# Value matmuls on array quarters and a new order within the step; the mask as a minimum

**Trace summary.** One profiled execution on the slowest core, in us unless ns is written; L12 is line 12 of the kernel. 1 busy time (PEld: TensorE's weight loads), 2 busy tenths in 40 slices (PEclk: granted clock), 3 DMA queues, 4 the chain that ended last, 5 costly groups with the idle time before them and its releaser, 6 DMA issues.

```text
span 327.1 us, 6568 instructions; the slowest of 8 cores (324.9 to 327.1 us)
## 1 busy us (share of the span) xinstructions
PE 316.3 (97%) x2782; PEld 202.0 (62%) x2782; DVE 211.7 (65%) x323; ACT 189.6 (58%) x267; POOL 52.2 (16%) x49
## 2 busy tenths in 40 slices
PE   7999999999999999999999899999999999999991
PEld 3564648645757565568874687557867576874440
DVE  3567495447645555465378557559879998778076
ACT  4567484375444745654666838954777657664221
POOL 2000000000101110202110120241422232343203
PEclk9999999999999999999999999999999999999998
DMA  5899970245601042031232252021033521000003
GB/s 138 255 283 301 314 275 0 70 190 192 194 2 27 40 130 64 2 130 56 75 130 85 112 192 66 2 64 66 6 124 128 193 68 64 3 3 0 2 0 128
DMA packets 13566, 34.16 MB, mean 104 GB/s; under 512 B 1760, under 2 KB 6368, under 8 KB 13536
## 3 DMA queue, kind: packets, MB, share of 16 engines
q1 hardware_dynamic: 13536, 33.73, 32.7%
HBM read 32.68 MB, written 1.05 MB: 103 GB/s over the span
## 4 chain that ended last, share of the span: by engine, by line
PE 75%; DVE 15%; ACT 4%; issue 3%; DMA 1%; DVEq 0%; SPq 0%; ACTq 0%
PE proj L725 48%; PE arg L735 7%; DVE w_lo L1060 4%; PE arg L800 4%; PE arg L778 3%; PE proj L745 3%; PE o_acc L828 3%; DVE sp L1119 2%; PE arg L875 2%; PE o_acc L745 2%; PE sums L745 2%; PE sums L794 1%; DVE sp_lo L1096 1%; ACT wt_hi L977 1%; DMA raw<-in_w_blocks_dram 1%
## 5 line engine op out<-in xcount | busy, mean ns | idle before, releaser
L1292 POOL TENSOR_TENSOR wt_lo<-wt,wt_hi 128x640 f16<-128x640 f32 (+11 forms) x24 | 41.4, 1725 | 236.9 <-ACT wt_hi L977 236.9
L725 PE MATMUL proj<-xo_hi,w_hi 128*128 128x256 f16 (+1 forms) x192 | 53.3, 277 | 0.0
L725 PE MATMUL proj<-xo_lo,w_hi 128*128 128x256 f16 (+1 forms) x192 | 53.2, 277 | 0.0
L725 PE MATMUL proj<-xo_hi,w_lo 128*128 128x256 f16 (+1 forms) x192 | 53.2, 277 | 0.0
L725 PE MATMUL proj<-w_hi,xt_hi 128*128 128x256 f16 (+1 forms) x160 | 47.1, 294 | 0.0
L725 PE MATMUL proj<-w_lo,xt_hi 128*128 128x256 f16 (+1 forms) x160 | 47.0, 294 | 0.0
L725 PE MATMUL proj<-w_hi,xt_lo 128*128 128x256 f16 (+1 forms) x160 | 47.0, 294 | 0.0
L1083 DVE TENSOR_SCALAR sp<-arg 128x640 f32<-128x640 f32 (+11 forms) x24 | 21.9, 912 | 32.5 <-PE arg L778 32.3
L1060 DVE SCALAR_TENSOR_TENSOR w_lo<-raw,w_hi 128x1024 f16<-128x1024 f32 (+2 forms) x31 | 36.8, 1214 | 3.1 <-ACT w_hi L904 3.0
L725 PE MATMUL proj<-xt_hi,w_hi 128*128 128x512 f16 x96 | 36.5, 380 | 0.1
L725 PE MATMUL proj<-xt_lo,w_hi 128*128 128x512 f16 x96 | 36.4, 379 | 0.0
(11 more groups left out here) (149 smaller groups left out, 584.9 us busy)
## 6 DMA issues: line engine op xcount, KB each, us to landing
raw<-in_w_blocks_dram SPq DMA_DIRECT2D x20, 512.0 KB, 4.4
raw<-in_x_blocks_dram SPq DMA_DIRECT2D x8, 512.0 KB, 4.9
raw<-in_w_out_dram SPq DMA_DIRECT2D x8, 512.0 KB, 3.9
k_all<-in_w_blocks_dram SPq DMA_DIRECT2D x8, 192.0 KB, 7.3
raw<-in_x_own_dram SPq DMA_DIRECT2D x4, 288.0 KB, 6.4
k_all<-in_w_blocks_dram SPq DMA_DIRECT2D x2, 512.0 KB, 8.5
v_all<-in_w_blocks_dram SPq DMA_DIRECT2D x2, 512.0 KB, 10.7
k_all<-in_x_blocks_dram SPq DMA_DIRECT2D x2, 512.0 KB, 12.5
```

The lines of the kernel that those rows point to most:

```text
L725: last = mm(unit_banks[bank(u)][:, cols], lhs, rhs, start=start, stop=stop, skip_group_check=True)
L1292: nc.gpsimd.tensor_tensor(seen(wt_lo[:, n % 2, :], n), seen(wt[:, :], n), seen(wt_hi[:, n % 2, :], n), ALU.subtract).then_inc(wtl_done, 1)
```

**Timings so far.**

| | us |
|---|---|
| time, median of 2 runs (327.56 to 329.12) | 328.34 |
| profiled execution, its own time | 328.86 |
| its span, slowest core | 327.1 |
| PE busy | 316.3 (97%) |
| VectorE (DVE) busy | 211.7 (65%) |
| ScalarE (ACT) busy | 189.6 (58%) |
| GpSimd (POOL) busy | 52.2 (16%) |

**Computes.**

```python
proj = jnp.einsum('bsd,de->bse', h_res, w_in[layer])
b_c, c_c, h_c, z_c, q, k, v, z_a = jnp.split(proj, 8, axis=-1)
conv_out = jax.nn.silu(z_c) * _short_conv(b_c, c_c, h_c, conv_w[layer])
attn_out = jax.nn.silu(z_a) * _stick_breaking_attention(q, k, v)
mix = jnp.concatenate([conv_out, attn_out], axis=-1)
sub = jnp.einsum('bse,ed->bsd', mix, w_out[layer])
h_res = _layer_norm(DEEPNORM_ALPHA * h_res + sub, ln_gain[layer], ln_bias[layer])
...
# in _stick_breaking_attention, for each block of queries
z = jnp.einsum('bhqd,bhkd->bhqk', qb, kb)
neg_log_keep = jnp.where(strict, jax.nn.softplus(z), 0.0)
after = lax.cumsum(neg_log_keep, axis=3, reverse=True) - neg_log_keep
log_w = jax.nn.log_sigmoid(z) - after
w = jnp.where(strict, jnp.exp(log_w), 0.0)
outs.append(jnp.einsum('bhqk,bhkd->bhqd', w, vb))
```

**Modification.** The mask of future keys was a matmul of an identity times 8 with a tile of 0 and -60000, at the start of the accumulation of the scores. It is now a minimum on VectorE against a limit tile, in place on the 16 queries of each head that lie in the block of the keys, ahead of the clamp. The values' matmuls write 32 rows of the output instead of 64. A step does the triangle's matmuls, three early pieces (ten in step 10), the block sums, the values of step n - 1, the scores of step n + 2, and the rest of the pieces. The splits of x blocks 10, 9 and 8 come later in the order.

```diff
+MORE_EARLY = {step_of(0, SUB - 1) - 2: 7}
+EARLY = 3
 def early_count(n):
-    return (len(FILLS[n]) + 1) // 2
+    return min(len(FILLS[n]), EARLY + MORE_EARLY.get(n, 0))
...
-    -5: x(10),
-    -4: x(9),
-    -3: x(8),
+    -4: x(10),
+    -3: x(9, 8),
...
-                for parity in range(2):
-                    mm(seen_by(arg[n % 2][:, :], n, parity)[:, :, 0:RUN], root_id[:, :], future[:, 0:len(pairs), :],
-                       start=True, stop=False, skip_group_check=True)
...
-                                      c[rows_h, pair, first_query:OWN], start=False, stop=(i == 2),
+                                      c[rows_h, pair, first_query:OWN], start=(i == 0 and at == 0), stop=(i == 2),
...
+            def sums_of_block(n):
...
+                last.then_inc(sums_ready, 1)
...
-                        for parity in range(2):
-                            cols = slice(pair * PART + parity * HEAD_DIM, pair * PART + (parity + 1) * HEAD_DIM)
-                            last = mm(seen(o_acc[head_rows(parity), :], n)[:, at, :], a[:, b // SUB, b % SUB, cols],
+                        for quarter in range(PART // QUAD):
+                            parity, rows = quarter * QUAD // HEAD_DIM, slice(quarter * QUAD, (quarter + 1) * QUAD)
+                            cols = slice(pair * PART + rows.start, pair * PART + rows.stop)
+                            last = mm(seen(o_acc[rows, :], n)[:, at, :], a[:, b // SUB, b % SUB, cols],
                                       seen_by(c[:, n % 2, :], n, parity)[:, at, :],
                                       start=(n == 0 and i == 0 and at == 0), stop=(i == 2), skip_group_check=True)
...
                 sums_within(n)
                 for u, piece in FILLS[n][:early]:
                     unit_piece(u, piece)
+                if has_sums(n):
+                    sums_of_block(n)
+                if n >= 1:
+                    values(n - 1)
                 if n + 2 < NS:
                     scores(n + 2)
-                if n >= 1:
-                    values(n - 1)
                 for u, piece in FILLS[n][early:]:
                     unit_piece(u, piece)
...
+            def hide_future(n):
+                own_block = seen(arg[n % 2][:, :], n)[:, :, 0:RUN]
+
+                dve.wait_ge(z_ready, n + 1)
+                if n == 0:
+                    dve.wait_ge(limit_done, 3)
+                nc.vector.tensor_tensor(own_block, own_block, limit[:, 0:2 * len(pairs_of(n)), :], ALU.min)\
+                    .then_inc(hidden_done, 1)
+
             def clamp(n):
 
-                dve.wait_ge(z_ready, n + 1)
+                dve.wait_ge(hidden_done, n + 1)
...
                 if n + 2 < NS:
+                    hide_future(n + 2)
                     clamp(n + 2)
```

More of the change, by code:

```diff
@@ L54 @@
 UNSEEN = -60000.0
+NO_LIMIT = 1e30
 CARRY_MAX = 1024.0
@@ L427, in layer_program @@
         tri = sb("tri", [PART, PART], F16)
-        root_id = sb("root_id", [PART, PART], F16)
         future_f32 = sb("future_f32", [PART, PAIRS, RUN], F32)
-        future = sb("future", [PART, PAIRS, RUN], F16)
+        limit = sb("limit", [PART, HEADS, RUN], F32)
         ones = sb("ones", [PART, QUAD], F16)
@@ L456, in layer_program @@
         consts_done = sem("consts_done")
-        small_loaded, future_done = sem("small_loaded"), sem("future_done")
+        small_loaded, limit_done = sem("small_loaded"), sem("limit_done")
         raw_loaded = [sem(f"raw_loaded{i}") for i in range(RAW + EARLY_ROOMS)]
@@ L464, in layer_program @@
         z_ready, arg_ready = sem("z_ready"), sem("arg_ready")
+        hidden_done = sem("hidden_done")
         min_done, exp1_done, ln_done = sem("min_done"), sem("exp1_done"), sem("ln_done")
@@ L482, in layer_program @@
         block = ctx.enter_context(nc.Block())
-        N_CONSTS = 11
+        N_CONSTS = 9
         first_banks = [t[:, half * BANK:(half + 1) * BANK] for t in arg for half in range(2)] + [sums[:, :], o_acc[:, :]]
@@ L778, in scores @@
                             last = mm(seen_by(arg[n % 2][:, :], n, parity)[:, at, :], a[rows_h, b // SUB, pair, keys],
-                                      c[rows_h, pair, first_query:OWN], start=False, stop=(i == 2),
+                                      c[rows_h, pair, first_query:OWN], start=(i == 0 and at == 0), stop=(i == 2),
                                       skip_group_check=True)
                 last.then_inc(z_ready, 1)
+            def sums_of_block(n):
+                for half in range(HALVES):
+                    for parity in range(2):
+                        quadrant = slice((2 * half + parity) * QUAD, (2 * half + parity + 1) * QUAD)
+                        heads = slice(half * len(pairs_of(n)) // 2, (half + 1) * len(pairs_of(n)) // 2)
+                        for i, part in enumerate((sp_hi, sp_lo)):
+                            last = mm(sums_of(n, quadrant, half), ones[:, :],
+                                      seen_by(part[:, n % 2, :], n, parity)[:, heads, :],
+                                      start=(i == 0), stop=(i == 1), skip_group_check=True)
+                last.then_inc(sums_ready, 1)
             def sums_within(n):
-                _, _, c0 = STEPS[n]
                 pe.wait_ge(spl_done, n + 1)
-                if has_sums(n):
-                    for half in range(HALVES):
-                        for parity in range(2):
[L791 to L797, removed]
                 for i, part in enumerate((sp_hi, sp_lo)):
@@ L850, in _ @@
                         pe.wait_ge(consts_done, N_CONSTS)
-                        pe.wait_ge(future_done, 1)
                         scores(0)
@@ L1165, in _ @@
                     dve.wait_ge(small_loaded, 32)
-                    nc.vector.tensor_copy(future[:, :, :], future_f32[:, :, :]).then_inc(future_done, 1)
+                    for parity in range(2):
+                        heads = slice(parity * PAIRS, (parity + 1) * PAIRS)
+                        nc.vector.tensor_scalar(limit[:, heads, :], future_f32[:, :, :], -UNSEEN / 2, NO_LIMIT,
+                                                ALU.add, ALU.mult).then_inc(limit_done, 1)
+                    dve.wait_ge(limit_done, 2)
+                    nc.vector.tensor_scalar(limit[:, :, :], limit[:, :, :], ROOT * UNSEEN, None, ALU.max)\
+                        .then_inc(limit_done, 1)
                 for i in splits_at(slot):
@@ L1170, in _ @@
                     for n in range(2):
+                        hide_future(n)
                         clamp(n)
@@ L1273, in _ @@
         def _(pool):
-            fills = [(ones_row, 1.0), (tri[:, :], -ROOT), (root_id[:, :], 0.0), (p_id[:, :], 0.0), (ones[:, :], 1.0),
+            fills = [(ones_row, 1.0), (tri[:, :], -ROOT), (p_id[:, :], 0.0), (ones[:, :], 1.0),
                      (p_bias[:, :], math.log(P_SCALE)), (eps[:, :], LN_EPS), (w_scale[:, :], W_SCALE)]
@@ L1282, in _ @@
             nc.gpsimd.affine_select(out=tri[:, :], in_=tri[:, :], compare_op=ALU.is_ge, fill=0.0, **below)\
-                .then_inc(consts_done, 1)
-            nc.gpsimd.affine_select(out=root_id[:, :], in_=root_id[:, :], compare_op=ALU.not_equal, fill=ROOT, **below)\
                 .then_inc(consts_done, 1)
```

**Effect.** New time over old: 1.0359, so slower.

| | before | after |
|---|---|---|
| median time of the undisturbed runs, us | 328.3 | 340.2 |
| ratio of times, 95% interval | | 1.0359 (1.0336 to 1.0382) |
| median span of the undisturbed cores, us | 325.6 | 337.7 |
| span of core 7, us | 325.7 | 337.4 |
| PE busy, core 7, us | 314.45 | 312.5 |

The kernel is 3.6% slower: 11.9 us of time, 12.1 us of span.

What follows compares the result with a forecast made beforehand. The prediction took TensorE to bound the kernel, so its time and new waits count. It summed 328.34 - 1.2 + 2.2 - 0.8 - 0.7 + 0.8 = 328.6 us and forecast 328.5 us, range 325.0 to 332.0.

Steps and rivals of the forecast that it cites:

- The step that failed: Step 10: ten early pieces end a key unit well before its scores, removing most of a wait; -0.8 us.
- The sums' delay elsewhere: Sums some 2 us later; carry additions and the split behind them do not quite fit in the last two steps; +0.8 us.
- The other side: Steps 11 to 22: VectorE, standing at add_carry, stalls TensorE 0.7 us a step, giving 336 us; slower by over 2%: 0.08.
- Values on quarters: First eight steps: 192 added value matmuls at 20 ns an issue, +3.1 us at most, taken as +2.2 us.
- The mask: All 24 steps: 48 mask matmuls removed from TensorE, -1.2 us; VectorE's minimum 0.25 us each, 6 us in all, off the path.
- VectorE's minimum: Replaces the mask matmuls: 0.25 us each, 6 us in all, off the path while TensorE has fills.
- Earlier scores: Late waits of TensorE: scores that come earlier ease them, -0.7 us.

**Why the prediction was wrong.**

The prediction said 328.5 us (325.0 to 332.0), no change beyond 2%; measured were 340.2 us, 3.6% slower.

- **The main cause.** The block sums were moved behind the early pieces of projection, and in step 10 behind ten of them. VectorE's carry needs the sums, ScalarE's next high part needs the carry, and both engines work in program order, so everything behind stood too, also the takings (the reads out of PSUM) of finished projection units that TensorE waits for next. With the sums alone put back ahead of the triangle's matmuls the cores took 329.2 us instead of 337.7 us, against 325.6 us before: 8.5 of 12.1 us. With the sums moved ahead in step 10 only they took 331.6 us: 6.1 us from one step. There VectorE idled 4.54 us ahead of the carry, ScalarE 7.50 us ahead of the high part, and then TensorE 4.1 us ahead of the scores.
- **The step that failed.** Step 10 has ten pieces ahead of its scores and its sums, the others three. The prediction took the ten early pieces of step 10 as a gain of 0.8 us, since a key unit would end well before its scores. It does, but that the unit is computed is not that it is taken: its takings come behind the carry in VectorE's and ScalarE's programs, and the same ten pieces hold the carry's input back for 6.5 us. The wait of 0.8 us became one of 4.1 us, a loss with its clock of 6.1 us where a gain of 0.8 us stood in the sum. The prediction set the sums "some 2 us" later in every step, which holds for three pieces and not for ten.
- **The sums' delay elsewhere** was priced at 0.8 us, for the last two steps. With three pieces ahead of the sums as the only change to the old kernel the cores took 328.0 us against 325.6 us, 2.4 us more. VectorE's wait for the sums rose from 4.7 us to 38.3 us in the whole change. Most of that is idle time off the path; what was missed is which work stands behind it.
- **The other side** was named rightly in kind, VectorE standing at the carry, but as 0.7 us a step over twelve steps, with a chance of 0.08. It came as one large wait and a few small ones.
- **The clock** was not in the sum. Behind the 4.1 us wait the windows of one microsecond show a granted clock of 0.50, the lower of its two levels (1.2 of 2.4 GHz), after a mixed one of 0.70, and it was back at 1.00 from 192 us on. 24 matmuls of projection took 4.39 us there and 2.73 us where step 10 had its sums after three pieces: 1.7 us. A second such stretch stands at 264 to 268 us (mean 0.64, by which some 1.4 us are lost, an estimate), behind the wait of 2.8 us for the attention output; before the change the clock was 1.00 in all windows of the steps. Shorter waits had it on some cores only: with late sums as the only change, a wait of 1.8 us was followed by 0.50 on one core, where 42 matmuls took 6.36 us, and by 1.00 on another, where they took 4.69 us.
- **Values on quarters** were priced at +2.2 us, at 20 ns for each of twice as many matmuls. They cost nothing that can be told: alone on the old kernel the ratio was 0.9996 (0.9952 to 1.0040), and in the same step 48 matmuls took 0.45 us where 24 on halves had taken 0.48 us, 9.4 ns each instead of 20 ns. "TensorE: Matmul & The Clock Gate" of the Trainium skill (Part 3: Packing small matmuls) has matmuls on different tiles of the array start about 4 ns apart; the trace agrees in kind only, as 9.4 ns are more than twice that, and here the measurement counts. The prediction also counted 192 added matmuls where there were 384 (768 instead of 384 in all): the later sixteen steps have 24 instead of 12. It set those at no cost, and they had none (0.49 us against 0.50 us in the first of them).
- **The mask** was priced at -1.2 us for TensorE, and VectorE's minimum at 0.25 us each. The minimum took 0.253 us each, 6.1 us in all. With the mask as a matmul in the changed kernel the cores took 338.5 us against 337.7 us: no part of the slowdown. With sums and early pieces as before, and the rest of the change kept, 327.5 us against 325.6 us remained (ratio 1.0046, 1.0028 to 1.0064). How much of these 1.9 us is the minimum, the values ahead of the scores or the later splits of x was not shown.
- **Earlier scores** were to ease the late waits by 0.7 us. No run has this alone. With the sums first again, three pieces (ten in step 10) instead of half a step ahead of values and scores made the cores slower, 329.2 us against 327.5 us: the values of the first step of the last phase then waited 2.0 us for the attention output instead of 0.8 us. On the cores that kept the full clock behind that wait it was 328.2 us, so 0.7 us of the 1.7 us are there without the clock.

**What to carry to other kernels.**

When the bounding engine has a small matmul group that feeds another engine's in-order program, price its place by everything that stands behind the consumer, not by the consumer's slack alone; list what the bounding engine will need next and look where it stands in those programs. Check each step of an irregular schedule by itself: the average step was delayed by three pieces, the one exception by ten, and that one made half of the loss. A wait of some microseconds on TensorE is to be priced with the clock it gets afterwards, and as the same wait can keep the full clock on one core and lose it on another, compare the clocks of the cores before a difference of 1 or 2 us is given to the schedule.

**What the runs showed of the hardware.**

- A granted clock of 0.50 follows the waits of TensorE of 4.1 us and 2.8 us in the kernel after. Behind a wait of 2.0 us (block sums first again) it followed on two cores of the six undisturbed ones and not on the other four; behind one of 1.8 us (late sums alone) it followed on core 0 and not on cores 1, 4 and 5. Windows of core 7 of the kernel after; the wait ends at 187.17 us:

```profile
187.00:188.00 1.00, 0.83 (x14) 0.68 (x15) 0.11 (x2) 1.00 (x2) 0.41 (x1) 1.00 0.00 0
188.00:189.00 1.00, 1.00 (x9) 0.77 (x8) 0.96 (x2) 1.00 (x2) 0.00 (x0) 0.70 0.00 0
189.00:190.00 1.00, 1.00 (x6) 0.73 (x5) 1.00 (x3) 0.89 (x2) 0.00 (x0) 0.50 0.00 0
190.00:192.00 2.00, 2.00 (x12) 1.45 (x10) 2.00 (x3) 1.04 (x2) 0.00 (x0) 0.55 0.00 0
192.00:194.00 2.00, 2.00 (x19) 1.60 (x17) 2.00 (x3) 1.50 (x2) 0.00 (x0) 1.00 0.85 213
```

- Matmuls of few columns come closer together on four quarters than on two halves: 48 in 0.45 us against 24 in 0.48 us, in the same step. With 128 live columns it is 0.78 us against 0.79 us.
